# GpSimd's low halves of the block slots, written in pieces of 256 elements: an encoder kernel on Trainium2

## The chip, the cores and the metric

The kernel runs on one core of a Trainium2 chip. The metric is the device time of one launch, in microseconds (us). It has five engines that matter here: TensorE (PE, with its weight loads as PEld), VectorE (DVE), ScalarE (ACT), GpSimd (POOL) and the queue of SyncE (SP), which issues the large transfers.

## The reference

Two batches of 256 tokens, 1024 wide, go through two layers and a last norm:

```
h = rmsnorm(x); u_a, v_a, q, k, v_b, g_a, g_b = split(h @ w_in)
y_a = spatial_gating(u_a, v_a);  y_b = diff_attention(q, k, v_b)
x = x + (sigmoid(g_a) * (y_a @ w_br[0]) + sigmoid(g_b) * (y_b @ w_br[1])) @ w_out
up = rmsnorm(x) @ w_up                      # 1024 -> 5632
a, b = split(depthwise_conv_width_3(up) + conv_b)
x = x + (gelu(a) * b) @ w_down              # 2816 -> 1024
```

All inputs and results are float32. The change touches only the product with `w_up`.

## The kernel before

**Products in three parts.** Each fp32 operand is split into a high half (rounded to fp32r) and a low half (value minus high half). TensorE computes high*high, high*low and low*high. ScalarE writes the high halves of the weights; the low halves are subtractions (`raw - hi`), on VectorE, on GpSimd or shared between them.

**Slots.** Weights come in slots of 256 columns, 1 MB each, by DMA into one of two buffers `raw[s % 2]`. An ordinary slot has its low half shared: VectorE takes the first rows in one instruction (L1259), GpSimd the rest in pieces of 256 elements per partition (L616, in the loop of `split`).

**Block slots.** Of the 22 slots of `w_up` in a layer the first four are ordinary; the other 18 (`z` = 0 to 17) are computed by a scheme with seven block products in place of eight. For each:

- VectorE makes four sums of quarters of the slot (`block_adds`, L1567, L1568, L1570, L1572), 512 elements per partition each, both inputs in SBUF, written to the tiles `s12` and `s34`.
- ScalarE makes four high halves (`block_hi`, L1024): `a1`, `s12`, `s34` (1024 elements per partition each) and `a22` (512).
- GpSimd makes the four low halves (`block_lo`, L666), the same shapes, one instruction each. It runs nothing else in this stage from slot 1 on, so its order is that of `for z` and `for n`.
- TensorE runs products 0 to 6 (`blocks`, L2049, L2050, L2054), each of 12 matmuls of 256 columns: eight that need only high halves of the weights, then four with the low half. Products 0, 1, 4 and 6 wait for low halves 0, 1, 2 and 3 (`s_lo`). Product 2 reads low half 1 too, product 3 low half 0, product 5 low half 2.
- Between the products ScalarE copies partial sums (`seed`, L1034, after products 0, 1 and 2), and VectorE adds to them (`block_sums`, L1578 after product 4 and L1580 after product 5). Product 6 waits for L1578.
- The result of slot `z` goes through the convolution: ScalarE takes the middle tap (`block_centre`, L1046), VectorE the two others (L1522, L1525), and for every second slot the gate (L1530), whose two inputs are both in SBUF. For block slots L1522 and L1525 read one input from PSUM.

**The order of the work** is written out by hand. VectorE in step `z`: the sums for slot z+1, the convolution of slot z-1, `block_sums` of slot z. ScalarE in step `z`: `block_centre` of z-1; `seed`, high half, `seed`, high half, `seed`, two high halves, those high halves being of slot z+1; gelu in odd steps. So GpSimd makes the low halves of slot z+1 while TensorE computes slot z, and it can't begin before product 0 of slot z is done.

**Buffers.** `raw` for slot z+2 is filled when the sums and all four low halves of slot z are done (SP, L464 and L465). VectorE's sums for slot z wait for the first three low halves of slot z-2 (L1566).

```
def block_lo(z, n):
    ...
    pool.wait_ge(s_hi, 4 * Z + n + 1)
    nc.gpsimd.tensor_tensor(out, src, f32(hi), ALU.subtract).then_inc(s_lo, 1)
```

At the start of the stage (slots 0 and 1) GpSimd also writes three low halves of the other operand (L656, 1024 elements per partition each), and VectorE's convolutions still read both inputs from SBUF.

Of the kernel before, what the change touches and what calls it, by code (L numbers as in the profile page):

```python
# [24 lines left out]
ALU = mybir.AluOpType  # L25
# [49 lines left out]
def nth(s):  # L75

    assert s < S_S or s >= S_D
    return s if s < S_S else s - SZ
# [5 lines left out]
def kd(s):  # L84

    s %= SLOTS
    return KD_BESIDE if 4 <= s < S_M1 else KD_FIRST if s < 4 else KD_REST
# [33 lines left out]
def encoder_kernel(nc, x_prompt, x_sample, rel_bias, g_mix, w_in, sgu_g, sgu_w, sgu_b, lam_qk, sub_g,  # L121
# [135 lines left out]
    def f32(ap):  # L257

        return ap.bitcast(F32)
# [39 lines left out]
    s_add, s_hi, s_lo = sem("s_add"), sem("s_hi"), sem("s_lo")  # L299
# [82 lines left out]
    def h_source(q):  # L382

        return {0: lambda: h_block(0, 0), 3: lambda: h_block(1, 0), 5: lambda: h_block(1, 1)}[q]() if q in (0, 3, 5) \
            else h_t[:, {1: 0, 2: 1, 4: 2, 6: 3}[q], :, :]

    def h_hi(q):

        return h_set[:, H_AT[q], :, :]

    def h_lo(q):

        if q in (0, 3, 5):
            return h_low[:, 4 * (q > 0):4 * (q > 0) + 4, SEQ * (q == 5):SEQ * (q == 5) + SEQ]
        return h_set[:, H_AT[q] + 1, :, :]
# [12 lines left out]
    def s_temp(z):  # L408

        return 2 if z == 0 else z % 2  # L410
# [176 lines left out]
    def _(pool):  # L587
# [6 lines left out]
        def add_squares(norm):  # L594

            for m in range(1, KT):
                pool.wait_ge(sq_ok, norm * KT + (m + 1))
                if m == 1:
                    nc.gpsimd.tensor_tensor(sq_sum[:, :], sq[0][:, :], sq[1][:, :], ALU.add).then_inc(sum_ok, 1)
                else:  # L600
                    pool.wait_ge(sum_ok, norm * (KT - 1) + (m - 1))
                    nc.gpsimd.tensor_tensor(sq_sum[:, :], sq_sum[:, :], sq[m % 2][:, :], ALU.add)\
                      .then_inc(sum_ok, 1)
                yield m
# [6 lines left out]
        for l in range(DEPTH):  # L611
            def split(s, off=0, n=8):
                p_ = s % 2
                pool.wait_ge(hi_split, 2 * (l * PLAIN + off) + 2 * (nth(s) + 1))
                for k in range(kd(s), n):
                    last = nc.gpsimd.tensor_tensor(w_lo[p_][:, k, :], raw[p_][:, k, :], f32(w_hi[p_][:, k, :]), ALU.subtract)  # L616
                last.then_inc(lo_pool, 1)

            split(1)
            for p in range(PAIRS):  # L620
                if (l, p) == (0, 0):
                    split(2)
                    split(3)
                    split(4)
                    split(5)
                    continue
                split(4 * p + 2)
                split(4 * p + 3)
                split(4 * p + 4)
                split(4 * p + 5)  # L630
            split(S_U + 2)
            split(S_U + 3)
            with pool.Fori(0, (S_O - S_M1) // 2) as t:
                for n in range(2):
                    split(S_M1 + n, off=2 * t)
            sums = add_squares(2 * l + 1)
            for n in range(PAIRS + 2):
                if n < PAIRS + 1:
                    split(S_O + n)
                for _ in range((0, 0, 1, 2, 2, 2)[n]):  # L640
                    next(sums)
                if n == PAIRS + 1:
                    split(S_O + n)
            def normalise(j):
                for k in (0, 2):
                    pool.wait_ge(h_gain_ok, l * KT + 4 * j + k + 2)
                    pool.wait_ge(rms_ok, 2 * l + 2)
                    nc.gpsimd.tensor_tensor(h[j][:, k:k + 2, :], h[j][:, k:k + 2, :],
                                            rms[:, :].unsqueeze(1).to_broadcast([P, 2, N]), ALU.mult).then_inc(h_ok[j], 1)

            def operand_lo(q):
                pool.wait_ge(h_hi_ok, l * 7 + H_ACT.index(q) + 1)
                if q == 5:
                    pool.wait_ge(spilled2, 16 * l + 16)
                    pool.wait_ge(h_t_ok, l * 4 + 4)
                nc.gpsimd.tensor_tensor(h_lo(q), h_source(q), f32(h_hi(q)), ALU.subtract).then_inc(h_lo_pool, 1)  # L656

            def block_lo(z, n):
                Z, p = l * SZ + z, z % 2
                t = s_temp(z)  # L660
                out, src, hi = ((a1_lo[p][:, :, :], raw[p][:, :, 0:P], a1_hi[p][:, :, :]),
                                (s12_lo[p][:, :, :], s12[t][:, :, :], s12_hi[p][:, :, :]),
                                (s34_lo[p][:, :, :], s34[t][:, :, :], s34_hi[p][:, :, :]),
                                (a22_lo[p], raw[p][:, 4:8, P:2 * P], a22_hi[p]))[n]
                pool.wait_ge(s_hi, 4 * Z + n + 1)
                nc.gpsimd.tensor_tensor(out, src, f32(hi), ALU.subtract).then_inc(s_lo, 1)  # L666

            normalise(0)
            split(S_F + 2)
            normalise(1)  # L670
            split(S_F + 3)
            block_lo(0, 0)
            block_lo(0, 1)
            operand_lo(4)
            block_lo(0, 2)
            operand_lo(5)
            block_lo(0, 3)
            operand_lo(6)
            for z in range(1, SZ):
                for n in range(4):  # L680
                    block_lo(z, n)
            split(S_D)
            if l == DEPTH - 1:
                for n in range(1, 12):
                    split(S_D + n, n=2 * OCH[n % 6][1])
                continue
            sums = add_squares(2 * l + 2)
            for j in range(PAIRS):
                for c in range(len(DCH)):
                    split(S_D + 3 * j + c + 1, n=DCH[(c + 1) % 3][1])  # L690
                    if c == 0:
                        for _ in range((0, 1, 2, 2)[j]):
                            next(sums)
            for _m in sums:
                pass
# [1462 lines left out]
```

## Time and profile before

| | us |
|---|---|
| median of 3 runs | 1777.44 (1775.38 to 1779.08) |
| the profiled execution's own time | 1771.03 |
| its span in the trace | 1769.2 |

| engine | busy us | share of the span | instructions |
|---|---|---|---|
| PE | 1690.7 | 96% | 9161 |
| DVE | 1157.3 | 65% | 1644 |
| ACT | 853.9 | 48% | 1535 |
| POOL | 892.2 | 50% | 784 |

The block slots run twice, once a layer, from about 544 to 767 us and from about 1420 to 1642 us of the span. Rows of the time line have start, duration, engine, line, operation, output and inputs, partitions x elements, count; in brackets stands the idle time before, and what ended it. Several like instructions in a row are merged (x4), with the time from the first's start to the last's end. The end of an instruction of VectorE or GpSimd lies some 0.04 to 0.1 us behind the start of the next.

### The profile page before, as it was taken

The numbers are of one execution on the slowest core, as the hardware profiler recorded it, in microseconds if no ns is written. First come the engines' busy times: TensorE is split into PE (matmuls) and PEld (weight loads), VectorE is DVE, ScalarE is ACT, GpSimd is POOL, SyncE is SP. The second block draws the span as 40 slices with busy tenths as digits, with TensorE's granted clock in tenths as the row PEclk, the third lists the DMA queues.
The fourth block names the chain that finished last, engine by engine and source line by source line (L and its number), as shares of the span: only waits on it lengthen the run. The fifth ranks groups of instructions, "written<-read, shape, count | busy, mean of one in ns | idle before, by whom it ended". The sixth has DMA issues, their size and how long they took to land. (4 is left out here: it accounts for less than half of the span.)

```text
span 1769.2 us, 24563 instructions
## 1 busy us (share of the span) xinstructions
PE 1690.7 (96%) x9161; PEld 1467.7 (83%) x9161; DVE 1157.3 (65%) x1644; ACT 853.9 (48%) x1535; POOL 892.2 (50%) x784
## 2 busy tenths in 40 slices
PE   9999999999995999999999999999999859999998
PEld 7888888888875999988888888888888759999886
DVE  5778875433368899972146887745333788999822
ACT  5766743223353566652256756432224636666423
POOL 3433433333476788853343433334335668888522
PEclk9999999999997999999999999999999979999999
DMA  8322232223231222243252222222332412333332
GB/s 262 108 78 90 72 119 73 95 95 142 96 119 48 96 96 96 96 145 100 92 187 96 72 78 90 96 96 92 97 143 76 139 48 80 101 100 103 132 113 77
DMA packets 147319, 182.78 MB, mean 103 GB/s; under 512 B 3040, under 2 KB 130706, under 8 KB 146194
## 3 DMA queue, kind: packets, MB, share of 16 engines
q1 hardware_dynamic: 147090, 181.35, 30.7%
q8 instruction: 63, 1.03, 0.3%
q14 instruction: 38, 0.31, 0.1%
q10 hardware_dynamic: 128, 0.09, 0.0%
HBM read 170.92 MB, written 10.50 MB: 103 GB/s over the span
## 5 line engine op out<-in xcount | busy, mean ns | idle before, releaser
L616 POOL TENSOR_TENSOR w_lo<-raw,w_hi 128x256 fp32r<-128x256 f32 x596 | 472.9, 828 | 740.6 <-ACT w_hi L718 740.6
L1814 PE MATMUL banks<-xg_hi,w_hi 128*128 128x512 f32 x768 | 302.3, 394 | 9.4 <-DVE w_lo L1259 9.4
L1815 PE MATMUL banks<-xg_lo,w_hi 128*128 128x512 f32 x768 | 300.5, 391 | 0.0
L1816 PE MATMUL banks<-xg_hi,w_lo 128*128 128x512 f32 x768 | 300.2, 391 | 0.0
L1259 DVE TENSOR_TENSOR w_lo<-raw,w_hi 128x768 fp32r<-128x768 f32 (+2 forms) x110 | 97.3, 885 | 167.8 <-ACT w_hi L717 167.6
L666 POOL TENSOR_TENSOR s_lo<-s,s_hi 128x1024 fp32r<-128x1024 f32 x72 | 194.7, 2725 | 13.5 <-ACT s_hi L1024 13.5
L1814 PEld LDWEIGHTS banks<-xg_hi,w_hi 128*128 128x128 f32 x768 | 145.1, 189 | 40.2 <-DVE w_lo L1259 11.0
L2049 PE MATMUL banks<-h_set,s_hi 128*128 128x256 f32 x576 | 148.3, 289 | 28.3 <-ACT banks L1034 15.1
L1816 PEld LDWEIGHTS banks<-xg_hi,w_lo 128*128 128x128 f32 x768 | 144.9, 189 | 30.5
L1815 PEld LDWEIGHTS banks<-xg_lo,w_hi 128*128 128x128 f32 x768 | 145.2, 189 | 28.8 <-issue 0.2
L717 ACT ACTIVATE w_hi<-raw 128x768 fp32r<-128x768 f32 (+2 forms) x111 | 80.6, 726 | 174.8 <-PE banks L1816 86.0
L718 ACT ACTIVATE w_hi<-raw 128x1280 fp32r<-128x1280 f32 (+3 forms) x111 | 148.6, 1339 | 0.0
L2049 PEld LDWEIGHTS banks<-h_set,s_hi 128*128 128x128 f32 x576 | 112.9, 196 | 30.1 <-ACT s_hi L1024 14.0
L666 POOL TENSOR_TENSOR a_lo<-raw,a_hi 128x1024 fp32r<-128x1024 f32 x36 | 90.6, 2516 | 77.4 <-ACT a_hi L1024 77.4
L2050 PE MATMUL banks<-h_set,s_hi 128*128 128x256 f32 x432 | 111.1, 288 | 0.0
L810 ACT ACTIVATE logit<-logit,neg_max 128x256 f32<-128x256 f32 x128 | 64.1, 502 | 89.6 <-DVE neg_max L1315 89.3
L1046 ACT ACTIVATE conv<-banks,par 128x512 f32<-128x512 f32 x72 | 55.8, 778 | 96.1 <-DVE banks L1580 70.1
L2054 PE MATMUL banks<-h_set,s_lo 128*128 128x256 f32 x576 | 94.4, 287 | 0.8 <-POOL s_lo L666 0.8
L1024 ACT ACTIVATE s_hi<-s 128x1024 fp32r<-128x1024 f32 x72 | 75.7, 1054 | 34.9 <-DVE s L1572 19.1
L1849 PE MATMUL banks<-w_hi,xg_hi 128*128 128x512 f32 x224 | 87.5, 391 | 0.0
L1850 PE MATMUL banks<-w_hi,xg_lo 128*128 128x512 f32 x224 | 87.4, 390 | 0.0
L1851 PE MATMUL banks<-w_lo,xg_hi 128*128 128x512 f32 x224 | 87.1, 389 | 0.0
(247 smaller groups left out, 4250.2 us busy)
## 6 DMA issues: line engine op xcount, KB each, us to landing
raw<-in_w_in SPq DMA_DIRECT2D x55, 1024.0 KB, 5.1
raw<-in_w_up SPq DMA_DIRECT2D x44, 1024.0 KB, 5.1
raw<-in_w_br SPq DMA_DIRECT2D x16, 1024.0 KB, 4.9
raw<-in_w_down SPq DMA_DIRECT2D x12, 1024.0 KB, 5.0
x_spill<-x_res SPq DMA_DIRECT2D x4, 2048.0 KB, 7.6
x_res<-x_spill SPq DMA_DIRECT2D x4, 2048.0 KB, 9.2
raw<-in_w_out SPq DMA_DIRECT2D x8, 1024.0 KB, 4.9
raw<-in_w_down SPq DMA_DIRECT2D x8, 896.0 KB, 4.6
```

Source lines behind the costliest of these rows:

```text
L616: last = nc.gpsimd.tensor_tensor(w_lo[p_][:, k, :], raw[p_][:, k, :], f32(w_hi[p_][:, k, :]), ALU.subtract)
L666: nc.gpsimd.tensor_tensor(out, src, f32(hi), ALU.subtract).then_inc(s_lo, 1)
L718: nc.scalar.activation(w_hi[s % 2][:, kd(s):n, :], raw[s % 2][:, kd(s):n, :], ACT.Copy).then_inc(hi_split, 1)
L1259: nc.vector.tensor_tensor(w_lo[p_][:, 0:kd(s), :], raw[p_][:, 0:kd(s), :], f32(w_hi[p_][:, 0:kd(s), :]), ALU.subtract).then_inc(lo_vector, 1)
L1814: nc.tensor.matmul(out, w_hi[w][:, k, cols], x_hi[:, a, :], start=first and k == 0, stop=False)
L1815: nc.tensor.matmul(out, w_hi[w][:, k, cols], x_lo[:, a, :], start=False, stop=False)
L1816: mm = nc.tensor.matmul(out, w_lo[w][:, k, cols], x_hi[:, a, :], start=False, stop=last and k == kt - 1)
L1849: nc.tensor.matmul(bank[t][:, :], xg_hi[:, a, cols], wide_hi[:, k, :], start=first, stop=False)
L1850: nc.tensor.matmul(bank[t][:, :], xg_lo[:, a, cols], wide_hi[:, k, :], start=False, stop=False)
L2049: nc.tensor.matmul(out, hi[:, k, :], x_hi[:, k, :], start=first and k == 0, stop=False, skip_group_check=True)
L2050: nc.tensor.matmul(out, hi[:, k, :], x_lo[:, k, :], start=False, stop=False, skip_group_check=True)
L2054: mm = nc.tensor.matmul(out, lo[:, k, :], x_hi[:, k, :], start=False, stop=k == 3, skip_group_check=True)
```

## The change

`block_lo` writes each low half in pieces of two rows of 128, which is 256 elements per partition: four pieces for `a1`, `s12` and `s34`, two for `a22`, together 14 instructions a slot in place of four. Only the last piece of a low half raises `s_lo`, so who waits for it waits for the whole. Nothing else changes: same elements, same order, same semaphores.

```diff
                 pool.wait_ge(s_hi, 4 * Z + n + 1)
-                nc.gpsimd.tensor_tensor(out, src, f32(hi), ALU.subtract).then_inc(s_lo, 1)
+                for k in range(0, (8, 8, 8, 4)[n], 2):
+                    last = nc.gpsimd.tensor_tensor(out[:, k:k + 2, :], src[:, k:k + 2, :], f32(hi[:, k:k + 2, :]), ALU.subtract)
+                last.then_inc(s_lo, 1)
```

## Rows read from the trace of the kernel before

**Rows 1.** Windows, slots 2 to 17 of layer 0: us, busy PE, PEld, DVE, ACT, POOL; clock.

```profile
591.10:766.60 175.50, 165.04 (x1347) 162.26 (x1346) 168.00 (x175) 109.25 (x162) 149.94 (x66) 1.00 0.29 96
```

**Rows 2.** Groups of VectorE in that window: busy us, mean ns, idle before.

```profile
L1567 DVE TENSOR_TENSOR s<-raw 128x512 f32<-128x512 f32 x15 | 28.8, 1922 | 0.0
L1568 DVE TENSOR_TENSOR s<-raw 128x512 f32<-128x512 f32 x15 | 26.7, 1779 | 0.0
L1572 DVE TENSOR_TENSOR s<-raw,s 128x512 f32<-128x512 f32 x15 | 25.6, 1709 | 0.5
...
L1522 DVE SCALAR_TENSOR_TENSOR conv<-banks,par,conv 128x510 f32<-128x510 f32 x32 | 23.6, 738 | 0.8 <-ACT conv L1046 0.8
L1530 DVE TENSOR_TENSOR g_f<-act,conv 128x512 f32<-128x512 f32 x16 | 21.5, 1344 | 0.5
L1570 DVE TENSOR_TENSOR s<-s,raw 128x512 f32<-128x512 f32 x15 | 10.2, 678 | 0.0
```

**Rows 3.** Time line of TensorE: product 6 of slot 1, slot 2's start, stage's end.

```profile
589.65 0.28 PE L2049 MATMUL banks<-h_set,a 128*128 128x256 f32 x1
...
591.09 0.28 PE L2049 MATMUL banks<-h_set,a_hi 128*128 128x256 f32 x1
...
766.41 0.40 PE L1814 MATMUL banks<-g_hi,w_hi 128*128 128x512 f32 x1
```

**Rows 4.** Waits of the whole run: us in total, times, longest us.

```profile
POOL a_lo L666 <- ACT a_hi L1024: 77.4, 34, 11.0
...
PE banks L2049 <- DVE banks L1578: 19.4, 30, 1.1
```

**Rows 5.** Time line of VectorE: the first sum for slot 5.

```profile
611.72 1.71 DVE L1567 TENSOR_TENSOR s<-raw 128x512 f32<-128x512 f32 x1
```

**Rows 6.** Time line of GpSimd, low halves of slots 4 and 5.

```profile
605.30 2.41 POOL L666 TENSOR_TENSOR a_lo<-raw,a_hi 128x1024 fp32r<-128x1024 f32 x1 [1.10 <-ACT a_hi L1024]
607.66 5.21 POOL L666 TENSOR_TENSOR s_lo<-s,s_hi 128x1024 fp32r<-128x1024 f32 x2
612.83 1.75 POOL L666 TENSOR_TENSOR h_low<-raw,h_low 128x512 fp32r<-128x512 f32 x1
616.17 2.55 POOL L666 TENSOR_TENSOR a_lo<-raw,a_hi 128x1024 fp32r<-128x1024 f32 x1 [1.59 <-ACT a_hi L1024]
618.69 5.67 POOL L666 TENSOR_TENSOR s_lo<-s,s_hi 128x1024 fp32r<-128x1024 f32 x2
```

**Rows 7.** Time line of GpSimd, pieces of ordinary slots: beside VectorE, then twice alone.

```profile
50.84 5.83 POOL L616 TENSOR_TENSOR w_lo<-raw,w_hi 128x256 fp32r<-128x256 f32 x7 [8.87 <-ACT w_hi L718]
...
800.93 2.82 POOL L616 TENSOR_TENSOR w_lo<-raw,w_hi 128x256 fp32r<-128x256 f32 x4 [7.58 <-ACT w_hi L718]
...
819.75 3.53 POOL L616 TENSOR_TENSOR w_lo<-raw,w_hi 128x256 fp32r<-128x256 f32 x5 [6.91 <-ACT w_hi L718]
```

**Rows 8.** Time line of VectorE beside the first of those.

```profile
53.39 1.98 DVE L1269 TENSOR_TENSOR q_st<-qk_f,q_st 64x512 fp32r<-64x512 f32 x2 [1.83 <-ACT q_st L789]
```

**Rows 9.** Time line of GpSimd, slot 1's last, slot 2's first, slot 17's last.

```profile
574.21 1.70 POOL L666 TENSOR_TENSOR a<-raw,a 128x512 fp32r<-128x512 f32 x1
583.88 2.41 POOL L666 TENSOR_TENSOR a_lo<-raw,a_hi 128x1024 fp32r<-128x1024 f32 x1 [7.96 <-ACT a_hi L1024]
...
755.45 1.29 POOL L666 TENSOR_TENSOR a<-raw,a 128x512 fp32r<-128x512 f32 x1
```

**Rows 10.** Time line of VectorE at the start of the stage.

```profile
569.17 2.88 DVE L1522 SCALAR_TENSOR_TENSOR conv<-up,par,conv 128x510 f32<-128x510 f32 x1
...
576.39 0.42 DVE L1578 TENSOR_TENSOR banks<-banks,m 128x256 f32<-128x256 f32 x1
```

**Rows 11.** DMA issues of the page: KB each, median us to landing.

```profile
raw<-in_w_up SPq DMA_DIRECT2D x44, 1024.0 KB, 5.1
```

**Rows 12.** Windows before the stage: a gap of TensorE, and the stretch behind it.

```profile
528.40:531.60 3.20, 0.06 (x1) 0.06 (x1) 3.17 (x4) 0.00 (x0) 2.27 (x3) 1.00 0.00 0
531.60:535.00 3.40, 3.40 (x8) 2.71 (x9) 3.40 (x4) 1.06 (x1) 0.00 (x0) 0.50 0.68 220
```

## The prediction

> **What bounds the kernel now.** TensorE is busy 96% of the span, so the page alone says that it decides. The windows view of the 16 regular slots (2 to 17) of layer 0 says more: of 175.5 us VectorE is busy 168.0, TensorE 165.0, GpSimd 149.9 [rows 1]. That is 10.97 us a slot, with three engines near the limit; and two of them hold each other up.
>
> TensorE's own pace is on its time line: one product takes 591.09 - 589.65 = 1.44 us, seven take 10.1 [rows 3]. Most of the other 0.9 is one wait ahead of product 6, for L1578 on VectorE, which the waits view names 30 times [rows 4]. VectorE is late because it never rests, and it never rests because of waits of its own, which the profile counts as busy: L1570 takes 0.68 us, but L1567, L1568 and L1572, of the same shape, take 1.7 to 1.9 in the mean and the gate L1530 1.34 [rows 2]. These five groups are 76 instructions and 112.8 us; at 0.68 each they would be 51.7. So 61 us, 3.8 a slot, are waiting. The time lines show for what: L1567 starts at 611.72 and ends at 613.43; GpSimd's low half beside it ends at 607.66 + 5.21 = 612.87 [rows 5, 6]. VectorE's instruction waited to its end, and then took its own 0.6. L1522, with one input in PSUM, stays at 0.74 [rows 2]. So instructions of VectorE with two inputs in SBUF take turns with GpSimd's, and a turn lasts one instruction.
>
> GpSimd pays as well: a low half of 1024 elements takes 2.41 us alone and 5.67 / 2 = 2.84 in turns [rows 6]. It still pauses 1.10 and 1.59 us a slot, until ScalarE's high half is there [rows 6]; the waits view has 34 of these [rows 4]. That pause, 1.35 in the mean, is all the room it has.
>
> **The change, part by part.**
>
> 1. *Shorter turns for VectorE: a gain.* It waits for a piece of 256, not for 1024. Among pieces, two instructions L1269 of 512 elements take 1.98 us together [rows 8], so 0.8 to 1.2 each. Then VectorE loses 1 to 2 us a slot in place of 3.8, is no longer late, and the wait ahead of product 6 can go.
>
> 2. *More instructions on GpSimd: a loss.* Alone, four pieces take 2.82 us and five 3.53: 0.70 for a further piece [rows 7]. From start to start, 1024 elements in one cost 2.37 (605.30 to 607.66 [rows 6]), 512 cost 1.26 (the last of all takes 1.29 to its end [rows 9]). A slot without collisions is now 3 x 2.37 + 1.26 = 8.4 us; after, 14 x 0.70 = 9.8. That is 1.4 more, as much as the pause.
>
> 3. *More turns: a second loss on GpSimd.* Seven pieces beside two instructions L1269 take 5.83 us where 6 x 0.70 + 0.74 = 4.94 would do: 0.45 a collision [rows 7, 8]. Now a slot's mean is 9.7 ((2.41 + 5.21 + 1.75 + 2.55 + 5.67 + 1.75) / 2 [rows 6]); less 8.4 this is 1.3, three collisions. VectorE's others get through in the pause. If GpSimd never pauses, all five a slot (four sums; two gates in every second slot) meet a piece: 5 x 0.45 = 2.25.
>
> So GpSimd would need 9.8 + 2.25 = **12.05 us a slot**, more than the 10.97 of now. Nothing takes that work off it; it becomes the bound, and TensorE's saved wait comes back as a longer one for low halves.
>
> 4. *The sum for one layer.* GpSimd starts slot 2 at 583.88 [rows 9]. From there: 16 x 9.8 = 156.8, and collisions with the sums of slots 3 to 17 (60) and with 16 gates, 76 x 0.45 = 34.2; together 191.0. It would end at 774.9, where it now ends at 756.7. TensorE goes on to 766.4 now, 10 us longer [rows 3, 9]; this lead is used up. Behind low half 1 of slot 17 TensorE still has 0.5 us of low matmuls and five products, 7.7 us, and GpSimd six pieces, 4.2; so it ends 3 to 4 behind GpSimd: about 778.5, 12 later than now.
>
> The start gives some back. Slots 0 and 1 hang on a chain through VectorE (L1522, there with two inputs in SBUF, takes 2.88; L1578 comes at 576.39 [rows 10]); with short turns L1578 can come some 5 us earlier, and with it TensorE's slot 1 and the high half that releases slot 2 on GpSimd. GpSimd itself, busy there until 575.9 [rows 9], gets 2.4 more for its pieces (five of 1024 at 4 x 0.70 - 2.37 = 0.43, two of 512 at 0.14) and one or two collisions: free at 579, so slot 2 starts at best 4.9 earlier. I take two thirds, 3.2. **A layer +9, both +18.**
>
> At no cost stand: SP's load for slot z+2, issued when slot z's last low half is done; it lands 5.1 us later [rows 11], within the next slot's 12. ScalarE, which has 66 us free in 175 [rows 1] and is released by TensorE and VectorE. The few more instructions to fetch: L616 runs as densely.
>
> On the profiled execution, 1771.0, this makes 1789; it lies 6.4 us under the median of the runs, 1777.4, to which I add the same 18: **1795 us**.
>
> *Bounds.* A collision: from 0.40 to 0.47 (2.84 - 2.37). The first takes 3.8 a layer off, the second adds 1.5. The start: all 4.9 (1.7 off) or nothing (3.2 more). A layer +4 to +13; both: 1785 to 1804.
>
> **A rule against the rows.** An extra instruction costs (2.82 - 2.41) / 3 = 0.14 us [rows 6, 7]. The Trainium skill (GPSIMD Engine Reference, Instruction dispatch) has one indirect call, tens of cycles, per instruction; at 50 cycles of its 1.2 GHz, an estimate from that page, ten more cost 0.4 us a slot, not 1.4, and GpSimd would need 11.05, about the pace of now. The rows decide against it.
>
> **Rivals.**
>
> - *Faster: the shorter turns cost GpSimd nothing.* VectorE's instructions would fall where a piece isn't reading. With 9.8 for the pieces the pace of now is kept up to (10.97 - 9.8) / 5 = 0.23 us a collision; near zero TensorE's 10.1 to 10.2 decides, the 0.75 ahead of product 6 goes 32 times, 24 us, and 4 a layer at the start: 1745. For it: VectorE's waits are real, and stop TensorE in every slot. Against it: 0.45 in rows of the same shape of piece. 0.12.
> - *No difference.* A piece costs less here than 0.70, or a collision 0.2 to 0.3, and loss and gain meet: 1777. 0.08.
> - *Slower by the clock too.* TensorE's mean pause grows from 0.9 to 1.9 us a slot, and since gates come in every second slot, one may reach 3. A gap of 3.2 us was followed by 3.4 us at 0.50, the level of 1.2 GHz [rows 12]. That costs 1.7 us of TensorE's work: 10.1 + 1.7 = 11.8 hides under 12.05, two such a slot (13.5) do not, 32 x 1.45 = 46 us more; a third of it: 1810. 0.12.
> - *Slower by full turns.* A collision costs GpSimd all of VectorE's 0.68: 76 x 0.23 = 17.5 more a layer, 1830. The rows speak against it with 0.45. The Trainium skill (SBUF — State Buffer, Who interferes with whom) says that a two-input instruction of VectorE and a reading one of GpSimd exclude each other, the second to issue blocking until the first finishes; the trace agrees on who waits for whom, not on the full length. 0.03.
>
> **How the numbers follow.** The forecast has 0.65. Slower by over 0.2% (3.6 us, about what a measurement of this kernel tells from no change): 0.65 + 0.12 + 0.03 = 0.80; within it 0.08; faster 0.12. The range holds the forecast's 1785 to 1804 and the clock's 1810 with some room, and goes down to the edge of no difference: 1779 to 1814. The faster case and full turns stay outside.
>
> **What would show it.** L666 504 times, 0.74 us alone and 1.2 in a collision, mean near 0.87; hardly a pause of GpSimd between slots, its wait for L1024 nearly gone; L1567, L1568, L1570 and L1572 all at 0.7 to 1.25; a slot every 12 us, and TensorE's wait for L1578 in part replaced by L2054 waiting for L666. The forecast is wrong if GpSimd still pauses a microsecond a slot, or if the slots come in under 10.9.

## The result, and the profile after

| | before | after |
|---|---|---|
| median of three runs, us | 1777.44 (1775.38 to 1779.08) | 1799.27 (1796.19 to 1800.64) |
| profiled execution, us (span) | 1771.03 (1769.2) | 1799.27 (1797.4) |
| mean granted clock of it | 0.984 | 0.973 |

The ratio is 1.0123, with a 95% interval of 1.0101 to 1.0145: the change makes the kernel 1.2% slower, 22 us by the medians and 28 between the two profiled executions.

The page of the changed kernel: busy time of the engines, GpSimd's and the clock's slices, the start of the chain that ended last.

```profile
PE 1705.4 (95%) x9161; PEld 1483.1 (83%) x9161; DVE 1116.5 (62%) x1644; ACT 851.9 (47%) x1535; POOL 968.7 (54%) x1144
...
POOL 3533433433568999963344434333335599989521
PEclk9999999999998999999999999999999989989999
...
POOL 8%; PE 8%; DVE 2%; DMA 1%; ACT 1%; issue 0%; ACTq 0%; SPq 0%; DVEq 0%
POOL s_lo L667 5%; PE banks L2128 2%; PE banks L2129 2%; PE banks L2130 2%; POOL a_lo L667 2%; DVE s L1569 1%; DMA raw<-in_w_up 1%; POOL h_low L667 1%; PE banks L2051 1%; POOL a L667 0%; PE banks L2056 0%; PE banks L2052 0%; POOL h_set L656 0%; ACT s_hi L1026 0%; DVE s L1572 0%
...
L667 POOL TENSOR_TENSOR s_lo<-s,s_hi 128x256 fp32r<-128x256 f32 x288 | 251.8, 909 | 22.4 <-ACT s_hi L1026 22.4
...
L667 POOL TENSOR_TENSOR a_lo<-raw,a_hi 128x256 fp32r<-128x256 f32 x144 | 113.7, 821 | 25.8 <-ACT a_hi L1026 25.8
```

GpSimd has the nines in both block stages, and its low halves now lead the part of the chain that lies in these stages. (Lines behind the low halves have moved down by two or more: L666 is L667, L1567 is L1569, L1578 is L1580, L2049 is L2051, L2054 is L2056.)

The windows view of GpSimd's slots 2 to 17 in layer 0 (us, busy PE, PEld, DVE, ACT, POOL, clock, DMA share, GB/s):

```profile
580.60:774.40 193.80, 171.99 (x1340) 169.79 (x1339) 150.69 (x173) 104.84 (x159) 186.11 (x226) 0.94 0.27 88
```

GpSimd is busy 186.1 of 193.8 us, where before it was 149.9 of 175.5 [rows 1]; VectorE has come free. GpSimd's time line for two slots has hardly a gap:

```profile
654.32 2.83 POOL L667 TENSOR_TENSOR a_lo<-raw,a_hi 128x256 fp32r<-128x256 f32 x4
657.11 7.41 POOL L667 TENSOR_TENSOR s_lo<-s,s_hi 128x256 fp32r<-128x256 f32 x8
664.49 1.44 POOL L667 TENSOR_TENSOR h_low<-raw,h_low 128x256 fp32r<-128x256 f32 x2
665.89 3.68 POOL L667 TENSOR_TENSOR a_lo<-raw,a_hi 128x256 fp32r<-128x256 f32 x4
669.54 7.39 POOL L667 TENSOR_TENSOR s_lo<-s,s_hi 128x256 fp32r<-128x256 f32 x8
...
678.28 2.84 POOL L667 TENSOR_TENSOR a_lo<-raw,a_hi 128x256 fp32r<-128x256 f32 x4
```

From 654.32 to 678.28 are two slots, 11.98 us each, and nothing is idle between them. Its waits between 580 and 775 us, which before were 28.2 us, 16 times, for L1024:

```profile
POOL s_lo L667 <- ACT s_hi L1026: 5.8, 2, 2.9
POOL a_lo L667 <- ACT a_hi L1026: 1.8, 2, 1.5
```

VectorE's groups of the layer's slots (busy us, mean ns, idle before), to be held against [rows 2]:

```profile
L1569 DVE TENSOR_TENSOR s<-raw 128x512 f32<-128x512 f32 x15 | 27.6, 1838 | 20.5 <-DMA raw<-in_w_up 20.5
...
L1570 DVE TENSOR_TENSOR s<-raw 128x512 f32<-128x512 f32 x15 | 17.3, 1150 | 0.0
L1572 DVE TENSOR_TENSOR s<-s,raw 128x512 f32<-128x512 f32 x15 | 17.2, 1150 | 0.0
L1532 DVE TENSOR_TENSOR g_f<-act,conv 128x512 f32<-128x512 f32 x16 | 16.6, 1040 | 0.6
L1574 DVE TENSOR_TENSOR s<-raw,s 128x512 f32<-128x512 f32 x15 | 15.5, 1031 | 0.5
```

Three of the four groups that waited in the kernel before are shorter: L1570, L1574 and the gate L1532 take 1.03 to 1.15 us in place of 1.78, 1.71 and 1.34. The third sum, L1572, which had met no low half before (0.68), now meets a piece and takes 1.15. The first sum of a slot is not shorter, still 1.84 in the mean. Of the run's 36, four took 7.4 to 7.8 us and the median 0.98. One of the four is in this stretch of the two time lines, GpSimd's first and then VectorE's:

```profile
583.36 5.63 POOL L667 TENSOR_TENSOR s_lo<-s,s_hi 128x256 fp32r<-128x256 f32 x8
588.93 1.45 POOL L667 TENSOR_TENSOR h_low<-raw,h_low 128x256 fp32r<-128x256 f32 x2
590.31 2.79 POOL L667 TENSOR_TENSOR a_lo<-raw,a_hi 128x256 fp32r<-128x256 f32 x4
596.02 6.47 POOL L667 TENSOR_TENSOR s_lo<-s,s_hi 128x256 fp32r<-128x256 f32 x8 [2.92 <-ACT s_hi L1026]
```

```profile
585.90 7.75 DVE L1569 TENSOR_TENSOR s<-raw 128x512 f32<-128x512 f32 x1 [2.44 <-DMA raw<-in_w_up]
593.57 0.68 DVE L1570 TENSOR_TENSOR s<-raw 128x512 f32<-128x512 f32 x1
```

The sum began at 585.90 and ended at 593.65. GpSimd meanwhile ran ten pieces at 0.70 each, as if alone; the sum came through only when GpSimd paused at 593.1 (590.31 + 2.79). I call this a lock-out. Behind it ScalarE's work and TensorE's came late: TensorE's waits between 590 and 780 us are

```profile
PE banks L2051 <- ACT banks L1036: 13.7, 5, 6.2
PE banks L2051 <- DVE banks L1580: 8.5, 5, 2.1
```

The first line was in no part of the forecast. The stage's last products (L1816; L1814 before) begin at 779.24 instead of 766.41, in a stage that began 1.0 us later.

### The profile page after: what moved, and what is told of

It reads as the page before. It is cut to its first block and busy times, and to the rows that moved or that the text cites. A ratio compares the mean times of both kernels' runs of the same rounds, so it can differ in the third digit from the quotient of the medians.

```text
span 1797.4 us, 24923 instructions
## 1 busy us (share of the span) xinstructions
PE 1705.4 (95%) x9161; PEld 1483.1 (83%) x9161; DVE 1116.5 (62%) x1644; ACT 851.9 (47%) x1535; POOL 968.7 (54%) x1144
## 3 DMA queue, kind: packets, MB, share of 16 engines
q8 instruction: 63, 1.03, 0.3%
## 5 line engine op out<-in xcount | busy, mean ns | idle before, releaser
L1816 PE MATMUL banks<-xg_hi,w_hi 128*128 128x512 f32 x768 | 302.9, 394 | 9.3 <-DVE w_lo L1261 9.3
L667 POOL TENSOR_TENSOR s_lo<-s,s_hi 128x256 fp32r<-128x256 f32 x288 | 251.8, 909 | 22.4 <-ACT s_hi L1026 22.4
L2051 PE MATMUL banks<-h_set,s_hi 128*128 128x256 f32 x576 | 153.5, 296 | 46.0 <-ACT banks L1036 37.6
L1816 PEld LDWEIGHTS banks<-xg_hi,w_hi 128*128 128x128 f32 x768 | 145.3, 189 | 40.1 <-DVE w_lo L1261 11.0
L719 ACT ACTIVATE w_hi<-raw 128x768 fp32r<-128x768 f32 (+2 forms) x111 | 80.6, 726 | 175.5 <-PE banks L1818 86.2
L2051 PEld LDWEIGHTS banks<-h_set,s_hi 128*128 128x128 f32 x576 | 116.3, 202 | 48.7 <-ACT s_hi L1026 36.0
L667 POOL TENSOR_TENSOR a_lo<-raw,a_hi 128x256 fp32r<-128x256 f32 x144 | 113.7, 821 | 25.8 <-ACT a_hi L1026 25.8
L2052 PE MATMUL banks<-h_set,s_hi 128*128 128x256 f32 x432 | 113.3, 292 | 0.0
L2056 PE MATMUL banks<-h_set,s_lo 128*128 128x256 f32 x576 | 97.1, 293 | 5.5 <-POOL s_lo L667 5.5
L2056 PEld LDWEIGHTS banks<-h_set,s_lo 128*128 128x128 f32 x576 | 83.5, 201 | 6.5 <-POOL s_lo L667 6.5
```

The costliest lines, as they stand in the source:

```text
L667: last = nc.gpsimd.tensor_tensor(out[:, k:k + 2, :], src[:, k:k + 2, :], f32(hi[:, k:k + 2, :]), ALU.subtract)
L1816: nc.tensor.matmul(out, w_hi[w][:, k, cols], x_hi[:, a, :], start=first and k == 0, stop=False)
L2051: nc.tensor.matmul(out, hi[:, k, :], x_hi[:, k, :], start=first and k == 0, stop=False, skip_group_check=True)
L2052: nc.tensor.matmul(out, hi[:, k, :], x_lo[:, k, :], start=False, stop=False, skip_group_check=True)
L2056: mm = nc.tensor.matmul(out, lo[:, k, :], x_hi[:, k, :], start=False, stop=k == 3, skip_group_check=True)
```

## The experiments

The theory: GpSimd is the bound of the changed kernel, by pieces (0.70 each) and collisions (0.45 each). Rivals: the lock-outs cost the time; the lower clock does; VectorE's chain from one L1580 to the next still does. A batch's own runs of the kernel before are given with it.

**First batch** (before: 1778.05). Pieces of 512, seven instructions a slot; the edit is shown against the changed kernel:

```diff
-                for k in range(0, (8, 8, 8, 4)[n], 2):
-                    last = nc.gpsimd.tensor_tensor(out[:, k:k + 2, :], src[:, k:k + 2, :], f32(hi[:, k:k + 2, :]), ALU.subtract)
+                for k in range(0, (8, 8, 8, 4)[n], 4):
+                    last = nc.gpsimd.tensor_tensor(out[:, k:k + 4, :], src[:, k:k + 4, :], f32(hi[:, k:k + 4, :]), ALU.subtract)
```

> Pieces of 512 elements, 7 instructions a slot. Pace theory (GpSimd's work and collisions set the slot once they pass 10.97 us): 7 x 1.26 + 5 x 0.45 = 11.1 us a slot, hardly more than the 10.97 of the kernel before: ratio 1.000 to 1.006, 1777 to 1788 us, GpSimd nearly without pause. Lock-out theory (the four waits of 7.4 to 7.8 us of VectorE's first sum cost the 22 us): equal to the kernel before where no such wait is seen, 15 to 25 us slower where there are some.

Measured: 1799.31 us, 1.0125 [1.0105, 1.0145]. Three extra instructions a slot in place of ten, and the same loss, outside both ranges that I had expected. GpSimd can't be the reason here, since it still waits for ScalarE (first fence, 591.1 to 766.6 us). TensorE waits for L1580 (second fence, 590 to 780 us).

```profile
POOL a_lo L667 <- ACT a_hi L1026: 26.5, 14, 3.7
```

```profile
PE banks L2051 <- DVE banks L1580: 20.1, 8, 2.5
```

VectorE's time line of one slot step of this kernel, from the sums behind one pair of L1580 and L1582 to the next:

```profile
658.60 0.73 DVE L1569 TENSOR_TENSOR s<-raw 128x512 f32<-128x512 f32 x1
659.25 1.78 DVE L1570 TENSOR_TENSOR s<-raw 128x512 f32<-128x512 f32 x1
660.96 1.78 DVE L1572 TENSOR_TENSOR s<-s,raw 128x512 f32<-128x512 f32 x1
662.77 1.68 DVE L1574 TENSOR_TENSOR s<-raw,s 128x512 f32<-128x512 f32 x1
...
665.92 1.48 DVE L1532 TENSOR_TENSOR g_f<-act,conv 128x512 f32<-128x512 f32 x1
...
668.88 1.44 DVE L1532 TENSOR_TENSOR g_f<-act,conv 128x512 f32<-128x512 f32 x1
670.24 0.42 DVE L1580 TENSOR_TENSOR banks<-banks,m 128x256 f32<-128x256 f32 x1
```

This is a step with gates: four sums, four convolution steps and two gates, 11.6 us in one unbroken series. The step without gates takes 10.1, TensorE's own pace, and can't make up for it. In the kernel before the two kinds of step had come out alike, at 10.9 and 11.0. So this variant loses by another mechanism than mine: collisions that fall in the long step count, those in the short one don't.

That is only part of the loss. The slots' lengths can be read from ScalarE's first seed in each:

```profile
636.88 0.37 ACT L1036 ACTIVATE banks<-banks 128x256 f32<-128x256 f32 x1 [0.66 <-PE banks L2056]
651.06 0.37 ACT L1036 ACTIVATE banks<-banks 128x256 f32<-128x256 f32 x1 [0.79 <-PE banks L2056]
661.14 0.37 ACT L1036 ACTIVATE banks<-banks 128x256 f32<-128x256 f32 x1 [0.66 <-PE banks L2056]
673.95 0.37 ACT L1036 ACTIVATE banks<-banks 128x256 f32<-128x256 f32 x1 [0.66 <-PE banks L2056]
```

The slot with gates takes 14.2 us the first time and 12.8 the second. VectorE's series and TensorE's wait of 2.5 us for L1580 are the same; the difference is TensorE's clock behind that wait (windows, the clock is the third number from the end):

```profile
646.80:650.20 3.40, 3.40 (x19) 3.40 (x20) 3.37 (x4) 1.46 (x2) 2.08 (x2) 0.58 0.05 6
670.70:674.10 3.40, 3.29 (x27) 3.33 (x28) 3.40 (x4) 1.70 (x3) 2.46 (x2) 1.00 0.02 5
```

Of the fourteen slots with gates that can be measured so in the two layers, eleven have such a stretch of 3.4 us at the lower level (1.2 GHz) and take 14.0 to 14.5 us; the three without one take 12.8. A twelfth stretch lies behind the last seed. Some 1.4 us twelve times makes an estimate of 17 us, of the 27 by which the two block stages are longer here than in the kernel before. In this variant, where GpSimd's work doesn't cover it, the clock costs more than half of the loss.

GpSimd waits for its own last low half before the next one:

```diff
+                if Z:
+                    pool.wait_ge(s_lo, 4 * Z + n)
                 pool.wait_ge(s_hi, 4 * Z + n + 1)
```

> As the changed kernel, and GpSimd waits, before the first piece of each low half, for the end of its own low half before (a small gap every 4 pieces at most). No VectorE sum should then take over 3.5 us. Pace theory: still 9.8 + 2.25 us a slot and a little for the gaps, so 1785 to 1800 us. Lock-out theory: the 22 us go, 1772 to 1782 us.

Measured: 1804.69, 1.0154 [1.0132, 1.0176]. The lock-outs are gone (the longest of 36 first sums is 1.30 us), the time is not; it lies above both ranges expected. But four waits a slot have a price of their own (GpSimd takes 24.6 us for two slots in place of 24.0), so this alone leaves the lock-outs' cost open.

The kernel before with GpSimd loaded by fills, which write unused memory:

```diff
                 nc.gpsimd.tensor_tensor(out, src, f32(hi), ALU.subtract).then_inc(s_lo, 1)
+                if 2 <= z and n in (1, 3):
+                    f = (l * (SZ - 2) + z - 2) * 2 + n // 2
+                    if f:
+                        pool.wait_ge(filled, f)
+                    nc.gpsimd.memset(filler[:, 0:(1024, 512)[n // 2]], 0.0).then_inc(filled, 1)
```

> The kernel before, its four long instructions a slot kept, with two fills of unused memory on GpSimd in slots 2 to 17 (1024 and 512 elements, about 0.9 and 0.5 us): the added work of the change without its shorter turns and without more places to collide. Pace theory: 8.4 + 1.4 + 5 x 0.45 = 12.1 us a slot if all sums collide, 1790 to 1800 us; if some sums slip in beside the fills, down to 11.2 us a slot and 1783. Lock-out theory: no wait of 7 us, so at most 1780.

Measured: 1851.86, 1.0415 [1.0391, 1.0439], more than any theory gave. It was meant to add load alone and didn't. GpSimd doesn't run through; it pauses for ScalarE:

```profile
637.13 2.40 POOL L668 TENSOR_TENSOR a_lo<-raw,a_hi 128x1024 fp32r<-128x1024 f32 x1 [4.95 <-ACT a_hi L1031]
```

What the fills did is shift the low halves, so that in the step with gates VectorE met a whole one of 1024 more often (sums of 2.44, 1.78 and 2.91 us, gates of 1.91 and 1.72), 14.2 us in a series, and a pair of slots took 26.7. This is again VectorE's chain, with stretches at the lower clock behind it (0.93 in layer 0's slots), and no test of GpSimd's load. Nor do the fills collide. Here the first gate waits for the end of a low half at 626.84 and then takes its own 0.55, to 627.39, all of it beside a fill that runs to 627.73:

```profile
624.44 2.40 POOL L668 TENSOR_TENSOR s_lo<-s,s_hi 128x1024 fp32r<-128x1024 f32 x1 [1.72 <-ACT s_hi L1031]
626.78 0.95 POOL L673 MEMSET filler<- 128x1024 f32 x1
```

```profile
625.48 1.91 DVE L1537 TENSOR_TENSOR g_f<-act,conv 128x512 f32<-128x512 f32 x1
```

Low half 0 alone in pieces of 256:

```diff
+                step = 2 if n == 0 else 4 if n == 3 else 8
+                for k in range(0, (8, 8, 8, 4)[n], step):
+                    last = nc.gpsimd.tensor_tensor(out[:, k:k + step, :], src[:, k:k + step, :], f32(hi[:, k:k + step, :]), ALU.subtract)
```

> Only low half 0 (the one that the sum L1572 and the gates meet) in four pieces, 7 instructions a slot. Both theories: GpSimd has 8.4 + 0.4 us and 3 to 4 collisions, 10.2 to 10.6 a slot, under 10.97; VectorE's L1572 takes 1.2 in place of 2.9 in every second slot and the gates 1.1 in place of 1.34, so TensorE's wait ahead of product 6 shrinks: 1763 to 1775 us. Were any splitting bad in itself it would be over 1780.

Measured: 1794.45, 1.0094 [1.0074, 1.0114], where I had expected a gain. From first seed to first seed its steps with gates take 11.9 and some 16 us by turns, those without 10.1, and the long ones again hold a stretch at the lower clock; the reading is that of the pieces of 512.

**Second batch** (before: 1774.9), made to part the two mechanisms. The gates are moved out of VectorE's chain, behind L1580 and L1582 of their step; in the changed kernel:

```diff
-                    convolve((z - 1) % 2, i, half, half_out(z - 1, half))
+                    convolve((z - 1) % 2, i, half, half_out(z - 1, half), gate=False)
...
                 block_sums(z)
+                if (z - 1) % 2:
+                    for half in range(2):
+                        gated(i, half, conv_count(1, i, half))
```

> The changed kernel with VectorE's two gates of every second step moved behind block_sums, out of the chain that TensorE waits for. Pace theory (GpSimd is never idle, its 24 us for two slots decide): the two slots even out, 12 and 12 us in place of 13 to 14 and 10 to 11, their sum stays: 1795 to 1800 us, and a few us less only if the low clock levels go. Chain theory (what VectorE has to do between two block_sums in a gate step decides): 2 to 3 us less every second slot, 1760 to 1775 us.

Measured: 1797.79, 1.0137 [1.0119, 1.0155]. Nothing is won, though VectorE's chain is 2 us shorter. Between 591.10 and 766.60 us:

```profile
591.10:766.60 175.50, 156.25 (x1246) 152.02 (x1245) 135.03 (x167) 97.91 (x147) 170.99 (x201) 0.99 0.28 91
```

GpSimd is idle 4.5 us of 175.5 and VectorE 40: the bound is GpSimd. The clock, too, is 0.99 here, against 0.94 in the changed kernel, at the same time in the end; in the changed kernel the clock costs next to nothing that the bound doesn't cost anyway.

The same move with pieces of 512:

> The same move on the kernel with pieces of 512, where GpSimd pauses some 2.5 us in two slots and a gate step takes 13 us while its neighbour takes 10 to 11. Chain theory: VectorE's two gates (2.9 us with their waits) leave the chain, so some of that comes back, bounded by the next step, which gets them: 5 to 15 us less than the 1799 without the move, 1784 to 1794. Pace theory: no change, 1799.

Measured: 1768.31, 0.9964 [0.9949, 0.9979]. The same move that gives nothing to pieces of 256 takes 1.6% off those of 512, 31 us by the medians of two batches, more than either theory had allowed. The clock is part of it: it is 1.00 in layer 0's slots here, 0.94 without the move. The gates' time line of this kernel, behind the block sums:

```profile
665.76 0.43 DVE L1587 TENSOR_TENSOR banks<-banks,m 128x256 f32<-128x256 f32 x1 [0.94 <-PE banks L2064]
666.10 2.74 DVE L1537 TENSOR_TENSOR g_f<-act,conv 128x512 f32<-128x512 f32 x2
```

So VectorE's chain is the bound at 512, and GpSimd at 256.

GpSimd's work cut down in the changed kernel: from slot 2 on only one of the two pieces of low half 3 is written.

```diff
-                for k in range(0, (8, 8, 8, 4)[n], 2):
+                for k in range(0, (8, 8, 8, 4 if z < 2 else 2)[n], 2):
```

> The changed kernel, from slot 2 on only one of the two pieces of low half 3 (the second half of that low half is left out, old values stand there): 0.70 us and some collisions less of GpSimd a slot, nothing else. Pace theory: 16 x 0.70 = 11 us a layer less, somewhat less where a pause opens: 1777 to 1784 us. Were VectorE's chain or the lock-outs the bound: within 5 us of the changed kernel, 1794 to 1800.

Measured: 1784.26, 1.0052 [1.0035, 1.0069], 13.5 us under the kernel with late gates in the same batch and 0.7% under the changed kernel by the ratios. One piece of 0.70 us less in 32 slots is 22.4 us; over half of it reaches the end, the rest turns into idle time of GpSimd (11.6 of 175.5 us, against 7.7 in the changed kernel).

The kernel before, with the gelu of the first half written into a free PSUM bank, so that one of two gates has one SBUF input:

```diff
-                nc.scalar.activation(act[half][:, :, :], conv[half][:, :, :], ACT.Gelu_apprx_tanh).then_inc(act_ok, 1)
+                out = act_psum if half == 0 and 2 <= i < FSLOT - 1 else act[half][:, :, :]
+                nc.scalar.activation(out, conv[half][:, :, :], ACT.Gelu_apprx_tanh).then_inc(act_ok, 1)
...
```

(In the part not shown the gate reads the same place.)

> The kernel before; for the gates of block slots ScalarE writes the first half's gelu to a free PSUM bank, so that one of the two gate instructions of VectorE reads only one input from SBUF. It should take 0.69 us in place of 1.34 and GpSimd should lose one collision (0.45) in two slots. VectorE has no pause in this kernel, so two slots get 0.4 to 0.65 shorter: 8 pairs x 2 layers, 6 to 10 us, 1767 to 1772, ratio 0.994 to 0.997. If TensorE or GpSimd were the only bound: 1.000.

Measured: 1764.18, 0.9945 [0.9932, 0.9959]. The two gates of one slot in its time line:

```profile
617.85 0.69 DVE L1533 TENSOR_TENSOR g_f<-banks,conv 128x512 f32<-128x512 f32 x1
...
620.01 1.55 DVE L1533 TENSOR_TENSOR g_f<-act,conv 128x512 f32<-128x512 f32 x1
```

An input from PSUM takes the gate out of the turns, and that shortens the chain of the kernel before.

**Third batch** (before: 1771.62). Pieces of 512, late gates and the gelu in PSUM together:

> Pieces of 512, both gates behind block_sums, and the first half's gelu in PSUM, so that one gate reads only one input from SBUF. In e8 (1768 us) two slots take 22.5 us, 10.1 and 12.4, with GpSimd near 20.8 and VectorE's chain of the step that now has the gates in front deciding. One collision and one turn less there: 0.5 us in two slots, 8 us in all, 1757 to 1764, ratio 0.990 to 0.994. Were GpSimd's work the bound, at 0.45 in two slots, about the same 7 us; were both off the path: 1768.

Measured: 1762.79, 0.9941 [0.9927, 0.9954]. Against the same kernel without the gelu in PSUM (0.9964) that is 0.2%, hardly clear of the noise.

Whole instructions for low halves 0 and 1, pieces of 256 for 2 and 3, late gates, gelu in PSUM:

```diff
+                step = 2 if n in (2, 3) else 8
+                for k in range(0, (8, 8, 8, 4)[n], step):
...
```

> The same two moves, but only low halves 2 and 3 (those made while VectorE's sums run) in pieces of 256, low halves 0 and 1 in one instruction each: 8 instructions a slot, GpSimd 8.4 + 0.6 us and at most 4.5 collisions, 11 us a slot or less. Chain theory: short turns where the sums stand, few elsewhere; 1755 to 1765 us, ratio 0.989 to 0.995. If short turns pull the collisions of the gates to long instructions (2.4 us of wait each): 1765 to 1775.

Measured: 1756.28, 0.9907 [0.9892, 0.9923]: faster than both kernels, by 15 us in its batch. Here GpSimd runs through 163.9 us without a pause, at a slot of 10.9 to 11.3 us, and TensorE is at full clock:

```profile
591.10:755.00 163.90, 156.64 (x1258) 152.52 (x1257) 138.00 (x166) 98.48 (x151) 163.90 (x122) 1.00 0.30 97
```

But its slots are no shorter than those of the kernel before. Measured from the start of the stage to the first block sum (L1578 in the kernel before) of slot 1, and from there to that of slot 17, the two layers take, in us of the profiled executions:

| | slots 0 and 1 | slots 2 to 17 |
|---|---|---|
| before | 44.3, 43.3 | 175.3, 175.8 |
| changed | 36.5, 37.6 | 195.0, 196.8 |
| pieces of 512 | 41.3, 38.8 | 192.7, 193.3 |
| before, gelu in PSUM | 44.3, 43.2 | 171.9, 172.2 |
| pieces of 512, late gates | 38.8, 38.8 | 178.9, 179.2 |
| the same, gelu in PSUM | 38.7, 38.8 | 175.9, 176.0 |
| pieces in low halves 2 and 3 | 35.7, 37.0 | 175.8, 176.1 |

The pieces gain 3.0 to 8.6 us a layer at the start, and that is the whole gain of the last three variants; in the regular slots they gain nothing. Only the gelu in PSUM alone makes these slots shorter, by 3.5 us a layer. Neither pieces in slots 0 and 1 alone, with the gelu in PSUM, nor the late gates alone on the kernel before were tried.

**Fourth batch** (before: 1773.39), for the lock-outs alone. One wait a slot in the changed kernel, ahead of low half 2:

```diff
+                if n == 2:
+                    pool.wait_ge(s_lo, 4 * Z + 2)
                 pool.wait_ge(s_hi, 4 * Z + n + 1)
```

> The changed kernel, and GpSimd waits for its own low half 1 before the first piece of low half 2, once a slot, just ahead of the place where the waits of 7.4 to 7.8 us of VectorE's first sum were seen. If these come from long unbroken series of pieces, none over 3.5 us is left. Whether they cost anything: if GpSimd's pace alone decides, 1794 to 1801 us as before the wait was added (the pauses behind a lock-out, some 6 us a layer, are made up for by the collisions that it spares); if they cost their length in TensorE's pauses (6 us, four times), 1772 to 1780.

Measured: 1794.52, 1.0120 [1.0103, 1.0136]. The first sums, min/median/max in ns:

```profile
L1571 DVE TENSOR_TENSOR s<-raw x36: 675/991/1272, 548.2 to 1643.0; 128x512 f32<-128x512 f32 x36
```

The lock-outs are gone and the ratio stays at that of the changed kernel, 1.0123, with intervals of 3 to 4 us either way. The traces show a small price: GpSimd takes 190.5 and 191.2 us for slots 2 to 17 of the two layers, 193.8 and 193.1 in the changed kernel, 5 us together, which the ratios can't tell from nothing. It is small because GpSimd has no collision while VectorE is locked out: what it spares there nearly pays for the pause behind.

## Why the prediction was right

The forecast was 1795 us in 1779 to 1814, slower with 0.80; the kernel takes 1799.27.

**Pieces, 9.8 us a slot: right.** A piece from start to start takes 0.70 us in the stage, four of them 2.83 in the fence above.

**Collisions, 0.45 each: right in price, fewer in number.** Eight pieces took 5.63 us beside the locked-out sum (583.36) and 7.41 beside four sums (657.11): 1.78 / 4 = 0.445 a collision. I counted 76 in slots 2 to 17. GpSimd's 193.8 us less 156.8 for 224 pieces and 7.7 for pauses leave 29.3, that is 65: a sum that is locked out, or falls in a pause, meets no piece.

**The pauses: missed.** The sum had none. The trace has 7.7 us, of which two of 2.9 stand behind lock-outs (one is the row at 596.02): the sums came late, and with them ScalarE's high halves. Two errors, 7.7 us of pauses and 4.9 of collisions that fell away (11 at 0.45), nearly cancel: GpSimd needed 193.8 us for 191.0 forecast. Without lock-outs it needs 190.5 (fourth batch), so the pace itself was forecast right. The start came as forecast (slot 2 at 580.57; I took 580.7). At the end TensorE was 4.8 us behind GpSimd, not 3 to 4. Layer 0 grew by 11.8 us (9 forecast): 2.8 more of GpSimd, 1 more of the end, less 1 of the start, which, counted from the stage's own, was 4.3 earlier (3.2 forecast). Layer 1 grew by 15.2: GpSimd 193.1, the end 7.4 behind it, the start only 2.4 earlier. The end holds a stretch at the lower clock (0.57 between 1656.5 and 1660.5 us) that costs TensorE about 1.7 us; why the start gave less is open. So the sum by the two profiled executions is 27 against 18, and its bound of 26 (twice 13) was a little passed; by the medians it is 21.8. The profiled execution of the kernel before lay 6.4 us under its median and that of the changed one on its own, which is the difference between 28 and 22. That 1795 lies within 5 us of the measured median is luck to this extent: the sum was 9 us short, and the profiled execution of the kernel before hid 6.4 of them.

**"L666 now decides": right, shown twice,** by the late gates, which gave nothing, and by the piece left out, which gave 13 us. With one wait a slot GpSimd is busy 174.4 of 175.5 us. The forecast that TensorE would wait for low halves (L2054) was wrong in form: it waits mostly for ScalarE's seed and for L1580, both of which hang on GpSimd through VectorE.

**"SP's load at no cost": right for the time, as far as the runs show, but VectorE does wait for it.** The load has a place in the chain, as the page's share for raw<-in_w_up tells. Low half 3 is written at 665.9; the load is issued behind it, and VectorE's sum starts at 671.14, 5.2 us later, having waited:

```profile
671.14 1.06 DVE L1569 TENSOR_TENSOR s<-raw 128x512 f32<-128x512 f32 x1 [1.47 <-DMA raw<-in_w_up]
```

But where the lock-outs are gone VectorE waits 25.1 us for loads in layer 0's slots, and GpSimd, the bound, still hardly pauses. What it would give to issue the load earlier was not tried.

**The rivals.** "Faster" fell by the price of a collision. "No difference" fell too. "The clock" did not decide: it fell to 0.94 in the stage, in stretches of 3.4 us about every second slot, but the kernel with late gates takes as long at 0.99. The forecast's condition for it held: a slot with a low stretch takes TensorE 13.9 us, its neighbour 10.1, and the 24.0 for both are GpSimd's. "Full turns" fell, 0.45 and not 0.68. For the dispatch of an instruction the forecast's estimate from the Trainium skill (GPSIMD Engine Reference, Instruction dispatch; tens of cycles each, taken as 50) gave 11.05 us a slot. The trace has 11.98 between two steady slots, and decides against it.

**What I had not seen:** that a step with gates and one without are different cases. In the kernel before they come out alike, and TensorE waits 0.6 to 0.7 us for L1578 in both, so VectorE's chain sets the pace in both. With pieces of 512 the steps with gates are set by that chain and by the clock behind it, and the others by TensorE at 10.1. That is why both variants with seven instructions a slot are about as slow as the changed kernel, and it was my expectations of these experiments that failed by it, not the forecast, whose bound lay above: 12.0 us a slot from GpSimd in the mean of both kinds of step.

## What to carry to other kernels

Cutting one engine's instructions to shorten another's turns pays only while the first has spare time for both the further instructions and the further collisions; here 1.35 us a slot of room stood against 2.35 more of work (12.05 less the 9.7 of before). Count a turn by the step in which it falls: a turn waited for in the step that the waiting engine bounds costs its full length, one in the other step is hidden. To give such work an input in PSUM takes it out of the turns at no cost to the other engine, and was the only move here that shortened the regular slots. Look also where a gain lies: the fastest kernel here has the regular slots of the kernel before, 10.99 and 10.96 us, and wins its 14 us of the two block stages in slots 0 and 1. And a wait of TensorE can cost more than its length, by the clock behind it: 12.8 us against 14.2 for the same step.

## What the runs showed of the hardware

- A two-input instruction of VectorE can be held for 5.9 to 7.9 us by a series of GpSimd's, up to eleven pieces long, though between other pieces such an instruction comes through. It came 4 times in 36 in the changed kernel (7.4 to 7.8 us), 4 times with the piece left out and twice with the late gates, always after nine or more pieces without a pause, and not after all such series; never where GpSimd waited on its own semaphore once a slot, and never with pieces of 512. Why the arbitration does this was not found.
- An instruction more on GpSimd costs 0.14 us (four pieces of 256 take 2.83 us, one of 1024 takes 2.41), and a collision 0.45 (1.78 us for four).
- A fill of 1024 elements on GpSimd takes 0.95 us and one of 512 0.53, under half of a subtraction of that size; a gate of VectorE with both inputs in SBUF ran beside one without waiting (0.55 us, behind the low half that ended at 626.84).
- TensorE's clock fell behind waits of 2.5 us for L1580 in the kernel with pieces of 512, to 0.58 over 3.4 us, but not behind each of them (1.00 at 670.70 us).
